# A two-layer hybrid decoder step in five column tiles instead of six

## The diff under test

The columns are cut into five tiles of 400, 464, 464, 464 and 272 + 128. The chunks are 16, 128, 128, 128 in the first, 112, 112, 112, 128 in the middle ones, and 16, 128, 128 and the sample chunk in the last: 19 prompt chunks for 17. The triangular matrices of a 112-row chunk are padded to 128 columns, and the decay of rows beyond a chunk's length is masked. Two residual buffers of 464 columns stand in place of three of 384: a tile's rows are loaded for its first norm into a buffer of the tile before it, and once more into its own buffer after the norm of the next tile. The squares of the norms go to buffers that are idle then, in place of a buffer of their own. The sample states have five buffers for six.

```diff
-NSS = 6
+NSS = 5
-TILES = [ST(272, 0, False), ST(384, 272, False), ST(384, 656, False), ST(384, 1040, False), ST(384, 1424, False), ST(256, 1808, True)]
+MID = (112, 112, 112, 128)
+TILES = [ST((16, 128, 128, 128), 0, False), ST(MID, 400, False), ST(MID, 864, False), ST(MID, 1328, False), ST((16, 128, 128), 1792, True)]
-TW = 384
+TW = 464
+def padded(L):
+
+    return 16 if L == 16 else 128
 def first_schedule(jobs):

-    a0, a1, a2 = [[("A", j, s) for s in a_steps(L)] for j, (kind, c0, L) in enumerate(jobs)]
+    a0, a1, a2, a3 = [[("A", j, s) for s in a_steps(levels(job))] for j, job in enumerate(jobs)]
     third = a0 + [("B", 0, s) for s in B_STATE + B_OUT]
     out = []
     for i in range(len(a1)):
         out += [a1[i], a2[i]] + third[i:i + 1]
     out += third[len(a1):] + [("B", 1, s) for s in B_STATE]
-    for s, late in zip(B_STATE[0:4], B_OUT[0:4]):
-        out += [("B", 2, s), ("B", 1, late)]
-    return out + [("B", 1, "t"), ("B", 2, "o0"), ("B", 2, "o1")] + [("B", 2, s) for s in B_END]
+    beside = [("B", 2, "v0"), ("B", 1, "sq"), ("B", 2, "v1"), ("B", 1, "ms"), ("B", 2, "S0"), ("B", 1, "rs"), ("B", 2, "S1"), ("B", 1, "on"), ("B", 1, "t")]
+    beside += [("B", 2, s) for s in ["o0", "o1"] + B_OUT]
+    for i, s in enumerate(a3):
+        out += [s] + beside[i:i + 1]
+    return out + [("B", 3, s) for s in B_STATE + B_END]
...
+    def squares(self, k, sg, dc):
+
+        n = TILES[k].NT
+        if sg == "F0":
+            return self.b["hT"][:, dc, 0:n]
+        return self.U[k % 3][:, dc, 3:3 + n]
...
-        self.xT = [self.sb("xT%d" % i, [128, 8, TW], F32) for i in range(3)]
+        self.xT = [self.sb("xT%d" % i, [128, 8, TW], F32) for i in range(2)]
...
         if k >= 3:
             sp.wait_ge(S["sty"], k - 3, "end")
+        elif k == 2:
+            sp.wait_ge(S["xn"], 1, "P", 7)
         for i in range(4):
...
-            sp.e.dma_start(out=self.xT[k % 3][:, 2 * i:2 * i + 2, 0:n], in_=src).then_inc(*S["ldx%d%d" % (k % 2, i)].mark(k))
+            buf = self.xT[k if k < 2 else (k + 1) % 2]
+            sp.e.dma_start(out=buf[:, 2 * i:2 * i + 2, 0:n], in_=src).then_inc(*S["ldx%d%d" % (k % 2, i)].mark(k))
+
+    def sp_rows_again(self, sp, k):
+
+        S, n = self.S, TILES[k].NT
+        if k + 1 < NTL:
+            sp.wait_ge(S["xn"], k + 1, "P", 7)
+        else:
+            sp.wait_ge(S["sty"], k - 2, "end")
...
@@ sp_proj
+                if idx == 2 and km + 1 < NTL:
+                    self.sp_rows_again(sp, km + 1)
@@ pool_sq
+            if sg == "F1":
+                pool.wait_ge(S["dn"], k, "M", dc + 1)
@@ act_up
+        if st.last and l == 0:
+            act.wait_ge(S["srec1"], "end")
@@ sp_pre
+        if TILES[k].last:
...
+            sp.wait_ge(S["srec0"], "end")
+            sp.e.dma_start(out=self.xT[k % 2].rearrange("p a b -> p (a b)")[:, 4 * n:8 * n], in_=self.xin[:, XCOL[k] + 4 * n:XCOL[k] + 8 * n]).then_inc(*S["ldr1"].mark(k))
@@ dve_pre
+            xv = self.x(k, dc)
+            if k:
+                dve.wait_ge(S["ldr%d" % (dc // 4)], k)
```

More of the change, by code:

```diff
@@ L97 @@
 NW = 7
-NSS = 6
-DMA_SEMS = (["vec", "cst", "ldst", "wba", "ldf0", "ldf1", "stst", "prec", "msk", "ldm", "sty", "cs"] + ["ldx%d%d" % (t, i) for t in range(2) for i in range(4)]
+NSS = 5
+DMA_SEMS = (["vec", "cst", "ldst", "wba", "ldf0", "ldf1", "stst", "prec", "msk", "ldm", "sty", "cs"] + ["ldx%d%d" % (t, i) for t in range(2) for i in range(4)] + ["ldr0", "ldr1"]
             + ["wl%d" % i for i in range(NW)] + ["wp%d" % i for i in range(NW)] + ["ws%d" % i for i in range(NW)] + ["cw"] + ["rec16%d" % i for i in range(4)]
@@ L117 @@
 NV = _vec_layout()
-C_ID, C_TRI, C_TRIS, C_ONES, C_NEG, C_NEGS, C_STR, C_M4, C_M16, C_META, C_INVC, C_PICK = 0, 128, 256, 384, 512, 640, 768, 896, 900, 916, 917, 977
-NCONST = 977 + 24
+C_ID, C_TRI, C_TRIS, C_ONES, C_NEG, C_NEGS, C_STR, C_M4, C_M16, C_OWN, C_INVC, C_PICK = 0, 128, 256, 384, 512, 640, 768, 896, 900, 916, 936, 996
+NCONST = 996 + 32
 M_FIRST = 7 * 64
@@ L137, in build_consts @@
     c[:, C_M16:C_M16 + 16] = p // 8 == np.arange(16)[None, :]
-    c[:, C_META] = (p < NMETA)[:, 0]
+    for k, st in enumerate(TILES):
+        for j, L in enumerate(st.chunks):
+            c[:, C_OWN + 4 * k + j] = (p < L)[:, 0]
     for gi, w in enumerate(WINS):
@@ L166, with __init__ @@
 class ST:
-    def __init__(self, nP, pos0, last):
-        self.nP, self.pos0, self.last = nP, pos0, last
+    def __init__(self, chunks, pos0, last):
+        self.chunks, self.pos0, self.last = chunks, pos0, last
+        self.nP = nP = sum(chunks)
         self.first = pos0 == 0
@@ L239, in chunk_jobs, with levels @@
 def chunk_jobs(st):
[L240 to L249, removed]
+    jobs, c = [], 0
+    for L in st.chunks:
+        assert c + 128 <= st.NT
+        jobs.append(("P", c, L))
+        c += L
+    return jobs + ([("S", c, 128)] if st.last else [])
+def levels(job):
+    return 3 if job[0] == "S" else {16: 4}.get(job[2], 7)
+def padded(L):
+    return 16 if L == 16 else 128
 def lv(kind, lev, part=""):
@@ L258, in level_of, with a_steps @@
     return "_abcdefg".index(name[1])
-def a_steps(L):
-    n = NLEV[L]
+def a_steps(n):
     out = ["g0", "g1", "d0", "d1", "k", "v"] + [s + h for s in ("kq", "kk", "li") for h in "01"] + [lv("Y", 1, p) for p in MERGE]
@@ L284, in chunk_schedule @@
         late = [("B", j - 1, s) for s in B_OUT] if j else []
-        for i, s in enumerate(a_steps(lev(j))):
+        for i, s in enumerate(a_steps(levels(jobs[j]))):
             out.append(("A", j, s))
@@ L404, in A, with x, x_in @@
         return ap
+    def x(self, k, dc):
+        n = TILES[k].NT
+        if TILES[k].last:
+            return self.xT[k % 2].rearrange("p a b -> p (a b)")[:, dc * n:(dc + 1) * n]
+        return self.xT[k % 2][:, dc, 0:n]
+    def x_in(self, k, dc):
+        return self.xT[k if k < 2 else (k + 1) % 2][:, dc, 0:TILES[k].NT]
+    def squares(self, k, sg, dc):
+        n = TILES[k].NT
+        if sg == "F0":
+            return self.b["hT"][:, dc, 0:n]
+        return self.U[k % 3][:, dc, 3:3 + n]
     def region(self, nbytes):
@@ L434, in layout @@
         self.neg = self.sb("neg", [128, 2, 128], BF16)
-        self.pick = self.sb("pick", [72, 24], BF16)
+        self.pick = self.sb("pick", [96, 32], BF16)
         self.msk = self.sb("msk", [128, NMASK], BF16)
@@ L448, in layout @@
         r_qkvz = self.region(32 * TW * 2)
-        r_small = self.region(4 * 3 * 64 + 8 * 3 * 32 + 1024 + 1024)
-        r_a = self.region(22528)
+        r_small = self.region(4 * NJ * 64 + 8 * NJ * 32 + 256 + 384 + 512 + 512)
+        r_a = self.region(20480)
         r_c = self.region(12288)
@@ L461, in layout @@
         for nm in ("u", "ax", "sp", "lnqk"):
-            b[nm] = A([128, 3, 16], F32)
+            b[nm] = A([128, NJ, 16], F32)
         for nm in ("g", "Gs", "bneg", "fd", "eG", "rinv", "gt", "epsq"):
[L464 to L467, removed]
+            b[nm] = A([128, NJ, 8], F32)
+        b["r3"] = A([128, 2, 32], F32)
+        b["G3"] = A([128, 2, 96], BF16)
+        b["GT"] = A([96, 2, 128], BF16)
         b["gx"] = A([128, 16, 8], F32)
@@ L517, in layout @@
         assert self.aoff <= r_qkvz[0] + 24 * TW
-        spare = self.xT[NTL % 3].rearrange("p a b -> p (a b)")
-        b["SS32"] = [spare[:, i * 1024:(i + 1) * 1024].rearrange("p (h v) -> p h v", v=128) for i in range(3)]
+        spare = self.xT[(NTL - 1) % 2].rearrange("p a b -> p (a b)")
+        assert 4 * last.NT <= 8 * TW - 1024
+        b["SS32"] = [ap.rearrange("p (h v) -> p h v", v=128) for ap in (spare[:, 8 * TW - 1024:8 * TW], self.Uf[NTL % 3][:, 0:2048].bitcast(F32))]
         self.within(r_a)
@@ L525, in layout @@
         first = lambda names, size: {nm: A(size, BF16) for nm in names}
-        spare = self.xT[2].rearrange("p a b -> p (a b)")
         self.within((r_h[0], r_s[1]))
-        v2 = {"X": spare[:, 0:1024], "eGr": spare[:, 1024:2048], "Xs": A([128, 1024], F32)}
+        v2 = {nm: A([128, 1024], F32) for nm in ("X", "eGr", "Xs")}
         v2.update(first(("T", "M0", "LI", "Kw", "At", "V", "kd", "Tt"), [128, 1024]))
         v2["WQ"] = A([128, 2, 1024], BF16)
-        small = spare[:, 2432:3072].bitcast(BF16)
-        v0 = {nm: spare[:, 2048 + 128 * i:2176 + 128 * i] for i, nm in enumerate(("X", "eGr", "Xs"))}
-        v0.update({nm: small[:, 128 * i:128 * i + 128] for i, nm in enumerate(("T", "M0", "LI", "At", "Tt"))})
+        v0 = {nm: A([128, 128], F32) for nm in ("X", "eGr", "Xs")}
+        v0.update({nm: A([128, 128], BF16) for nm in ("T", "M0", "LI", "At", "Tt")})
         v0.update({nm: self.Uf[2][:, 1024 * i:1024 * i + 1024] for i, nm in enumerate(("Kw", "V", "kd"))})
-        v0["WQ"] = small[:, 1024:1280].rearrange("p (a l) -> p a l", a=2)
+        v0["WQ"] = A([128, 2, 128], BF16)
         self.env = []
-        for own in (v0, {}, v2):
+        for own in (v0, {}, v2, {}):
             env = dict(b)
@@ L819, in sp_rows @@
             sp.wait_ge(S["sty"], k - 3, "end")
+        elif k == 2:
```

(73 more changed lines are left out.)

46 lines of the change are left out of this document (20 added, 26 removed).

## What the kernel has to compute

```python
def trunk(x, ...):
    for i in range(DEPTH):                       # DEPTH = 2
        h = rmsnorm(x, norm_mix[i])
        if i % N_MIXERS == 0:
            m, c, S = gdn_mixer(h, ...)          # projection 1024 -> 4112, conv of 4 taps, delta rule, 1024 -> 1024
        else:
            m, pbuf = pool_mixer(h, ...)         # window means 2/4/8/16, one 256x256 map per group
        x = x + m.astype(x.dtype)
        h = rmsnorm(x, norm_ffn[i])
        f, fbuf = conv_ffn(h, ...)               # 1024 -> 5632, conv of 3 taps, silu(a) * b, 2816 -> 1024
        x = x + f.astype(x.dtype)
    y = rmsnorm(x, norm_final)

def gated_delta_rule(q, k, v, g, beta, S0, chunk):
    ...
    T = lax.linalg.triangular_solve(lower + eye, ...)   # one per chunk and head
    ...
    def step(S, blk):                                   # chunks in sequence, the state S carried
        v_new = U_c - jnp.einsum('bhid,bhde->bhie', W_c, S)
        o = jnp.einsum('bhid,bhde->bhie', qd_c, S) + jnp.einsum('bhij,bhje->bhie', A_c, v_new)
        S = S * gt_c[..., None, None] + jnp.einsum('bhid,bhie->bhde', kd_c, v_new)
        return S, o
```

## Where the time went without the edit

| | before |
|---|---|
| time, median of 3 | 2114.35 us |
| time of the profiled execution | 2113.69 us |
| span of its slowest core (spans of the cores) | 2112.2 us (2095.3 to 2112.2) |
| TensorE matmul busy | 1769.7 us, 84%, 14,974 matmuls |
| VectorE busy | 1405.3 us, 67% |
| ScalarE busy | 1153.5 us, 55% |
| GpSimd busy | 930.1 us, 44% |
| read from and written to HBM | 411.39 MB, 70.90 MB |
| chain that ended last | TensorE 55%, VectorE 12%, issue 11%, ScalarE 9%, DMA 7%, GpSimd 4% |
| mean granted TensorE clock, slowest core | 0.923 |

### One profiled run, no edit

The page is one execution under the profiler, slowest core; times in us unless marked ns, Lnnn a source line. Parts: engine busy times, 40 slices in busy tenths (PEclk is TensorE's granted clock), DMA queues, the critical chain, the costliest instruction groups (busy, mean ns, idle before and its releaser), DMA issues.

```text
span 2112.2 us, 46706 instructions; the slowest of 8 cores (2095.3 to 2112.2 us)
## 1 busy us (share of the span) xinstructions
PE 1769.7 (84%) x14974; PEld 1172.1 (55%) x14974; DVE 1405.3 (67%) x2541; ACT 1153.5 (55%) x2467; POOL 930.1 (44%) x1131
## 2 busy tenths in 40 slices
PE   4677877877788988998988988986999959999497
PEld 3554565545655645655645655664565635468285
DVE  3546576677457687667687767677848658567584
ACT  3445575476347477637568537556735525146172
POOL 4622554465435385435274424352423355523532
PEclk9657898999889999999999999999999969999799
DMA  9993998759998959987757779753454456985254
GB/s 186 152 111 110 171 171 133 179 113 190 177 222 188 188 155 190 181 219 197 191 167 200 174 192 206 181 175 118 145 191 158 160 160 219 312 287 187 95 184 141
DMA packets 112395, 373.67 MB, mean 177 GB/s; under 512 B 12816, under 2 KB 14992, under 8 KB 111376
## 3 DMA queue, kind: packets, MB, share of 16 engines
q1 hardware_dynamic: 83968, 272.12, 40.3%
q0 software_dynamic: 28192, 98.56, 33.2%
HBM read 411.39 MB, written 70.90 MB: 228 GB/s over the span
## 4 chain that ended last, share of the span: by engine, by line
PE 55%; DVE 12%; issue 11%; ACT 9%; DMA 7%; POOL 4%; DVEq 0%; SPq 0%; ACTq 0%; POOLq 0%
PE pb L986 25%; PE pb L1396 12%; DVE arena L1097 5%; PE pb L1649 3%; DMA WS<-wts 3%; PE pb L988 2%; PE pb L977 2%; PE pb L879 2%; DMA w<-WS 2%; DVE U L897 1%; PE pb L1809 1%; DVE U L1564 1%; PE pb L1820 1%; ACT arena L1034 1%; ACT arena L1309 1%
## 5 line engine op out<-in xcount | busy, mean ns | idle before, releaser
L986 PE MATMUL pb<-U,WS 128*128 128x386 bf16 (+5 forms) x5376 | 966.4, 320 | 62.9 <-DVE arena L1097 40.7
L1097 DVE SCALAR_TENSOR_TENSOR arena<-pb,vecs_sb,arena 128x384 f32<-128x384 f32 (+3 forms) x1398 | 804.8, 600 | 197.5 <-ACT arena L1309 99.6
L986 PEld LDWEIGHTS pb<-U,WS 128*128 128x128 bf16 x5376 | 512.6, 100 | 343.2 <-issue 114.9
L1309 ACT ACTIVATE arena<-pb,vecs_sb 128x384 f32<-128x384 f32 (+2 forms) x528 | 345.3, 659 | 247.8 <-PE pb L986 217.9
L1373 POOL TENSOR_TENSOR arena<-arena 128x384 bf16<-128x384 f32 (+2 forms) x264 | 241.6, 915 | 433.3 <-ACT arena L1323 377.7
L1396 PE MATMUL pb<-arena,WS 128*128 128x384 bf16 (+1 forms) x2112 | 380.0, 323 | 10.7 <-POOL arena L1373 4.8
L1916 ACT ACTIVATE arena<-pb 128x256 bf16<-128x256 f32 (+1 forms) x447 | 178.0, 421 | 235.1 <-PE pb L1827 86.5
L1396 PEld LDWEIGHTS pb<-arena,WS 128*128 128x128 bf16 x2112 | 196.3, 99 | 112.4 <-issue 16.0
L773 POOL DMA_DIRECT2D WS<-wts x182 | 105.5, 581 | 239.9 <-DVE arena L1097 73.2
L860 POOL TENSOR_TENSOR sqF<-xT 128x384 bf16<-128x384 f32 (+1 forms) x120 | 101.1, 844 | 239.1 <-DVE xT L1432 167.2
L868 ACT ACTIVATE sqF<-xT 128x384 bf16<-128x384 f32 (+1 forms) x120 | 60.0, 503 | 211.1 <-DVE xT L1432 118.2
(11 more groups left out here) (217 smaller groups left out, 2261.9 us busy)
## 6 DMA issues: line engine op xcount, KB each, us to landing
WS<-w SPq DMA_DIRECT2D x264, 512.0 KB, 4.6
WS<-wts POOLq DMA_DIRECT2D x120, 512.0 KB, 10.1
WS<-w SPq DMA_DIRECT2D x130, 352.0 KB, 3.8
w<-WS SPq DMA_DIRECT2D x48, 512.0 KB, 8.2
WS<-wts POOLq DMA_DIRECT2D x62, 352.0 KB, 7.6
w<-WS SPq DMA_DIRECT2D x32, 352.0 KB, 6.5
w<-wts POOLq DMA_DIRECT2D x17, 512.0 KB, 20.6
xT<-xin SPq DMA_DIRECT2D x20, 384.0 KB, 9.8
```

The source lines that it names most:

```text
L986: i = pe.e.matmul(pb[:, 0:nP + H], lhsT=w, rhs=xn[:, 0:nP + H], start=(kc == 0), stop=(kc == 7), skip_group_check=st.last)
L1097: return dve.e.scalar_tensor_tensor(out=acc, in0=pb[:, tap:tap + n], scalar=w, in1=acc, op0=ALU.mult, op1=ALU.add)
L1309: act.e.activation(out=self.acc(k, sg, s), in_=pb[:, 2:2 + st.wide(2)], func=AF.Identity, bias=self.vcol(fcb, fc), scale=self.vcol(fcw, 2 ...
```

## On the chip

Change in run time: +2.3%.

The kernel after takes 2.33% longer: the ratio to the kernel before is 1.0233, with a 95% interval of 1.0206 to 1.026.

The account below looks back on a forecast made before the run. TensorE was taken to bound the steady part, with tile 0 held up by float32 weights. The terms -7 + 30 + 25 - 40 - 7 - 20 gave -19 us on 2,114 us; predicted 2,093 us, range 2,045 to 2,140.

Parts of the forecast that it names:

- 40 us of tile 0's idle time back: Tile 0, held up by float32 weight loads: 400 instead of 272 columns under the same weights recover 40 us.
- The other outcome that the prediction named: Whole kernel at 2,150 us: denser chunk chains and lone third chunk stall engines, sample-state waits add, tile 0 returns nothing.
- a loss over 2%: Whole kernel slower by over 2%, given a chance of 0.10.
- 18 us for a chunk: TensorE work of each chunk, from 53 us left for three chunks in the tile from 919 to 1,242 us.
- The first tile's lone chunk: Before tile 0's output projection: a third full chunk, mostly one chain, adds about 25 us of idle beyond its work.
- 7 us under the first projection: First projection, under the same float32 weights: 7 us more expected back.
- -7 us for one tile's fixed costs: TensorE, one tile fewer: saves only what goes beyond the columns, about 4 ns per matmul, 7 us.
- +30 us for chunks: TensorE work of two more prompt chunks, one full and one of 16 rows: some 30 us added.
- One tile's serial stretches: Norms and window sums of one tile fewer: 20 us of its 35 us of idle saved.
- The second read of the rows: Rows loaded again into the tile's own buffer: waits for work long done and costs nothing.
- the forecast of -19 us: Whole kernel: sum -7 + 30 + 25 - 40 - 7 - 20, on 2,114 us.

## Afterwards

### Why the prediction was wrong

The prediction was 2,093 us, in a range of 2,045 to 2,140 us; the kernel took 2164 to 2167 us against 2113 to 2115 us before, a ratio of 1.0233 (1.0206 to 1.026).

**The main cause.** The new tiling moves full chunks of the delta rule (blocks of up to 128 rows, each one chain of short steps over TensorE, ScalarE and VectorE) from where they are cheap to where they are dear. With one full chunk of the first tile left out, the time before tile 0's output projection fell by 46.8 us and the kernel stood at 1.0034 of the kernel before. With one of the second tile's four chunks left out, the stretch beside them (output projection and first FFN of tile 0) fell by 57.1 us, and the kernel took 2110.5 us for 2122.5 us of the kernel before, timed beside it. The same chunk in the fourth tile was worth 20.6 us. The change adds one chunk at each of the two dear places and takes one full chunk from the cheap ones, about 47 + 57 - 21 = 83 us, besides a chunk of 16 rows that was not measured alone. By the difference to the 53 us that the profiled span grew, the five tiles gave back some 30 us, 15 of them in the second FFN of tile 0.

**The step that failed: 40 us of tile 0's idle time back.** The prediction saw TensorE idle 79 us in tile 0 beside a DMA share of 0.88, and took the idle time for a wait on float32 weights that 128 more columns would fill. The DMA share did fall, to 0.66. The idle time rose by 12.6 us. Only in the second FFN were the transfers the path (62% of the chain before; TensorE idle 26.2 us, then 10.9). In the output projection and first FFN no transfer was on the chain; there it was the second tile's chunks. Leaving one of the three out of the kernel before shortened that stretch by 24.7 us, until the DMA share stood at 0.98 and transfers were 39% of the chain. So two things went wrong in the one term. Less came back than forecast: with the second tile's fourth chunk left out, TensorE idled 52.0 us in tile 0 for 74.8 before, 23 us less and not 40. And the fourth chunk itself, whose idle time the sum put at nothing, brought 35 us. The other outcome that the prediction named, 2,150 us by denser chunk chains, the lone chunk, waits on sample states and nothing back in tile 0, is near what came: its first two parts held, and the time was 14 us beyond it. The prediction gave a loss over 2% a chance of 0.10.

**The same mistake in the price of a chunk.** The prediction took 18 us for a chunk, the TensorE work of one of three chunks in a late tile, and used it for tile 0, too. In a late tile the whole price was 20.6 us (14.5 us of work). Beside the first half of tile 0 it was 57.1 us: 21.9 us of work and 35.2 us of waits, above all at the merging levels, for ScalarE or VectorE. That too little other work stands between the levels is how the waits read; no run varied it alone. The Trainium skill, in Perfetto Trace Analysis, section Optimization Strategy, says that the most contended engine of a kernel can change over time, and that it can pay to interleave such regimes besides optimizing within each. The prices here, 57.1 and 20.6 us for the same chunk at two places, agree in direction; no run here interleaves the stages differently.

**The first tile's lone chunk.** Predicted: 25 us of idle, less 7 us under the first projection, 18 us together. The idle time of everything before tile 0's output projection rose by 17.9 us. The sum held partly by luck: with the chunk left out the idle time fell by 20.5 us and not 25, and what is left over came to 3 us less for the forecast 7.

**The work.** Predicted -7 us for one tile's fixed costs and +30 us for chunks, +23 us; measured +36.7 us of TensorE busy time. The runs without a chunk give 26.3 us for the one in the first tile (mean clock 0.60 there), 21.9 us in the second and 14.5 us in the fourth: 26.3 + 21.9 - 14.5 = 33.7 us. That one tile fewer saves next to nothing in TensorE fits: 22 matmuls of 384 columns took 3.58 us, 163 ns each, and 22 of 464 columns 4.32 us, 196 ns each. The 7 us are themselves rounded up, as 1,430 times 4 ns is 5.7 us. The Trainium skill, in TensorE: Matmul & The Clock Gate, section Back-to-back issue gap, has columns / 2.4 + 2.5 ns as the gap of an isolated matmul at full clock, an estimate of 195.8 ns at 464 columns, and about 131 ns at 512 columns for a sustained stream with weight loads. The trace has such a stream at 196 ns: it agrees with the first figure, and not with the second.

**One tile's serial stretches.** Predicted 20 us less idle. Behind tile 0 it was 14.4 us less, and about 6 us of that belong to the full chunk that moved away (20.6 less 14.5 us, by the fourth tile's). That leaves some 8 us, an estimate by difference; no run took the serial stretches alone.

**The second read of the rows.** Predicted free, as it would wait for work long done. That does not hold in the last tile, where the read waits for a sample state to be stored and is on the chain. With all parts of the change but the tiling the ratio was 1.0031 (0.9996 to 1.0067), and the last tile was 6.5 us longer, which is less than the 8 us by which the kernel before itself was longer when timed beside it. Near nothing, and not the cause.

**The sum.** Idle in tile 0 missed by 53 us (+12.6 for -40), work by 14 us, the late idle by 6 us: with rounding the 72 us between the forecast of -19 us and the +53 us between the two profiled spans.

### What to carry to other kernels

Before idle time is put down to a busy resource, read the chain that ended last, stretch by stretch. One DMA share of 0.88 covered a half with no transfer on the chain and a half with 62%. The list of what TensorE itself waited for does not tell the two apart: in the whole of tile 0 of the kernel before it has 2.0 us on weight transfers, because the chain goes from a transfer to GpSimd, which loads the weights and waited 12.4 us for copies to be written, and only from there to TensorE. A piece of work that is a chain of short steps across engines has a price by place: here 20.6 us, 14.5 of them busy, in the fourth tile, and 57.1 us, 21.9 of them busy, in the second. When the tiling changes, count such pieces per stretch, not in total. Larger tiles save per-tile costs only on engines whose instructions have a fixed part, and here the engine on the path had 3 ns a matmul of it.

### What the runs showed of the hardware

A matmul took about 3 ns beyond its columns at 2.4 GHz, at 384 and at 464 columns alike (163 and 196 ns with 22 back to back, granted clock 1.00; the columns alone are 160 and 193 ns), so that one tile fewer, some 1,430 matmuls, was worth a few us by this estimate. VectorE's tap instruction (one tap of the convolutions) had a fixed part of some 200 ns, worked out from 612 ns at 384 columns and 495 ns at 272 before. There are 230 fewer of them in five tiles, and their busy time fell from 804.8 to 764.3 us, which is more than the 25 us by which VectorE's fell in a kernel that got slower. And where the first tile's chunks ran nearly alone, the mean granted clock was 0.55 (81 to 180 us before) and 0.60 (86 to 246 us after) of full speed, between the levels of 1.2 and 2.4 GHz. The same 273 matmuls of a full chunk were 26.3 us of TensorE work there (part of it other work, which ran at a higher clock without the chunk), 21.9 us beside tile 0 at 0.94, and 14.5 us between 761 and 1,534 us, at 0.96 to 0.97.
